# Conditioning and input projection in one block: input weights loaded and split beside the conditioning products

### What is the reference?

```python
mods = adaln(c, w_mod, b_mod)                # silu(c) @ w_mod + b_mod, six vectors of 1024; here two are needed
h = modulate(rmsnorm(x, norm1_g), shift1, scale1)
proj = h @ w_in                              # 1024 x 928: q latent 256, kv latent 128, rotary key 32, Fourier input 512
q = rmsnorm(q_lat, q_norm_g) @ w_uq
ckv = rmsnorm(kv_lat, kv_norm_g)
```

### Which lines change?

The block `modulation` is gone; its instructions are put into the engines' lists of `mixing_in`. The `w_mod` blocks lie now in buffers that are written later (`F`, `ckvT`, `kpeT`), the last two of the eight in the first two's places again; the products go to banks of `mixing_in`. The sync engine's list has the `w_mod` blocks, the first x tile and the pieces of `w_in` mixed. TensorE turns each block's rows to columns behind the next block's products, then transposes the first x tile. ScalarE rounds seven pieces ahead of modulating the first tile, VectorE splits five. The copies of the transposed cache move behind the pieces. ScalarE's six loads of cache and tables stand ahead of the silu.

```diff
-        modulation(nc, a, pers)
...
+        wm = [F[:, 4 * n:4 * n + 4, :].rearrange("p a (b c) -> p (a b) c", c=BC) for n in range(4)]
+        wm += [v[:, 0:DK * BC].rearrange("p (k c) -> p k c", c=BC) for v in (ckvT, kpeT)]
+        wm += wm[0:2]
...
         def _(sp):
...
-            load_x(0)
...
+            sp.dma_start(ident[:], a["k_ident"]).then_inc(vec_loaded, 16)
...
+            def load_block(n):
+                if n >= 6:
+                    sp.wait_ge(block_done, n - 5)
+                sp.dma_start(wm[n], w_m[:, :, n * BC:(n + 1) * BC]).then_inc(mw_loaded[n], 16)
+
+            for n in range(3):
+                load_block(n)
+                if n == 1:
+                    load_x(0)
             for i, (k, w, hi, _) in enumerate(pieces):
+                if i + 3 < NB:
+                    load_block(i + 3)
                 if i >= WR:
                     sp.wait_ge(whi_done, i - WR + 1)
                     sp.wait_ge(wlo_done, i - WR + 1)
...
         def _(act):
...
             act.dma_start(sn[:], a["k_rope_sin"].rearrange("(n p) r -> p n r", p=P)).then_inc(rows_loaded, 16)
+            act.wait_ge(vecT_copied, 1)
+            nc.scalar.activation(scol[:], vcol[:, 0:2 * DK].rearrange("p (c k) -> p c k", c=2), ACT.Silu)\
+                .then_inc(silu_done, 1)
...
+                if is_int(n) and n == 0:
+                    act.wait_ge(chain, 2)
...
             squares(0)
-            act.wait_ge(cT_done, 1)
-            nc.scalar.copy(ckvT[:, 0:PAST], sT_ps[:]).then_inc(cT_read, 1)
             for i, (k, w, hi, _) in enumerate(pieces):
-                if i == EARLY:
+                if i == 7:
                     modulate(0)
                 act.wait_ge(w_loaded[i % WR], 16 * (i // WR + 1))
                 nc.scalar.copy(hi[:, k, :], raw[i % WR][:, 0:w]).then_inc(whi_done, 1)
+            act.wait_ge(cT_done, 1)
+            nc.scalar.copy(ckvT[:, 0:PAST], sT_ps[:]).then_inc(cT_read, 1)
...
         def _(dve):
...
+            def w_rest(i):
+                k, w, hi, lo = pieces[i]
+                dve.wait_ge(whi_done, i + 1)
+                split_lo(nc.vector, lo[:, k, :], raw[i % WR][:, 0:w], hi[:, k, :]).then_inc(wlo_done, 1)
...
+            for n in range(NB):
+                if 4 <= n:
+                    w_rest(n - 4)
+                    if n == NB - 1:
+                        w_rest(4)
+                dve.wait_ge(block_done, n + 1)
+                nc.vector.tensor_copy(mrow[:, n * BC:(n + 1) * BC], mp[n % NPS][0:2, 0:BC]).then_inc(block_read, 1)
+                if n == 2:
+                    scale(0)
...
+            scaled_gain(nc.vector, Chain(dve, chain, 2, 0).link, gs1, mods, vcol, 1, 2)
+            modulate(0)
+            for i in range(5, len(pieces)):
+                w_rest(i)
             dve.wait_ge(cT_done, 2)
             nc.vector.tensor_copy(kpeT[NOPE:QK, 0:PAST], qT_ps[NOPE:QK, :]).then_inc(cT_read, 1)
-            for i, (k, w, hi, lo) in enumerate(pieces):
-                if i == EARLY:
-                    modulate(0)
-                dve.wait_ge(whi_done, i + 1)
-                split_lo(nc.vector, lo[:, k, :], raw[i % WR][:, 0:w], hi[:, k, :]).then_inc(wlo_done, 1)
...
         def _(pe):
...
+            def mods_transposed(n):
+                pe.wait_ge(block_read, n + 1)
+                for q in range(n * BC // P, (n + 1) * BC // P):
+                    last = nc.tensor.transpose(v_ps[:, 2 * q:2 * q + 2], mrow[:, q * P:(q + 1) * P], ident[0:2, 0:2])
+                return last
+
+            pe.wait_ge(vec_loaded, 96)
+            nc.tensor.transpose(v_ps[:, 0:VEC_ROWS], vrow[:], ident[0:VEC_ROWS, 0:VEC_ROWS]).then_inc(vecT_done, 1)
+            pe.wait_ge(silu_done, 1)
+            for n in range(NB):
+                pe.wait_ge(mw_loaded[n], 16)
+                for k in range(DK):
+                    last = nc.tensor.matmul(mp[n % NPS][0:2, 0:BC], scol[:, :, k], wm[n][:, k, :],
+                                            start=(k == 0), stop=(k == DK - 1))
+                last.then_inc(block_done, 1)
+                if n >= 1:
+                    mods_transposed(n - 1)
+            transpose_x(0)
+            mods_transposed(NB - 1).then_inc(modT_done, 1)
+
             pe.wait_ge(cache_loaded, 32)
...
-                if active(n, 0, NT - 1):
+                if active(n, 1, NT - 1):
                     transpose_x(n)
```

More of the change, by code:

```diff
@@ L184, in clear_semaphores @@
     sems.clear()
[L187 to L262, removed]
@@ L280, in mixing_in @@
         IN_W, HK, KQ = LATW + FW, DK // 2, QL // P
-        WR, EARLY = 4, 3
+        WR = 4
+        SEGS, BC = 2, 256
+        NB, NPS = SEGS * D // BC, 4
         raw = [sb(f"w_raw{s}", [P, IN_W]) for s in range(WR)]
@@ L305, in mixing_in @@
         HH = H // 2
+        vrow, mrow = sb("vec_rows", [VEC_ROWS, P]), sb("mod_rows", [2, SEGS * D])
+        v_ps, mp = pa_ps, [q_ps[0], q_ps[1], pf_ps, sT_ps]
         pieces = [(k, IN_W, w_hi, w_lo) for k in range(DK)] + [(k, H * QK, uq_hi, uq_lo) for k in range(KQ)]
@@ L323, in mixing_in @@
         mods, gs1, F, ckvT, kpeT, ident = (t[k] for k in ("mods", "gs1", "F", "ckvT", "kpeT", "ident"))
+        vcol, scol = t["vec_cols"], t["silu_cols"]
+        wm = [F[:, 4 * n:4 * n + 4, :].rearrange("p a (b c) -> p (a b) c", c=BC) for n in range(4)]
+        wm += [v[:, 0:DK * BC].rearrange("p (k c) -> p k c", c=BC) for v in (ckvT, kpeT)]
+        wm += wm[0:2]
+        mw_loaded = [sem(f"mod_w_loaded{n}") for n in range(NB)]
+        vec_loaded, vecT_done, vecT_copied = sem("mod_vec_loaded"), sem("mod_vecT"), sem("mod_vecT_copied")
+        silu_done, block_done, block_read = sem("mod_silu"), sem("mod_block_done"), sem("mod_block_read")
+        chain, modT_done, biased = sem("mod_chain"), sem("mod_transposed"), sem("mod_biased")
+        half_set = sem("in_neg_half")
         xp, xs = a["x_prompt"][0], a["x_sample"][0]
@@ L352, in load_x @@
                 sp.dma_start(xt[:], src).then_inc(x_loaded, 16)
-            load_x(0)
+            w_m = a["w_mod"][0].rearrange("(k p) n -> p k n", p=P)
             w_v = a["w_in"][0].rearrange("(k p) n -> p k n", p=P)
             uq_v = a["w_uq"][0].rearrange("(k p) n -> p k n", p=P)
+            sp.dma_start(ident[:], a["k_ident"]).then_inc(vec_loaded, 16)
+            rows = (("c_ctx", a["c_ctx"]), ("c", a["c"][0]), ("norm1_g", a["norm1_g"][0]),
+                    ("norm2_g", a["norm2_g"][0]), ("b_mod", a["b_mod"][0]))
+            r = 0
+            for _, src in rows:
+                n = src.shape[0] // P
+                sp.dma_start(vrow[r:r + n, :], src.rearrange("(k p) -> k p", p=P)).then_inc(vec_loaded, 16)
+                r += n
+            def load_block(n):
[6 more added lines that the diff above has]
+                    load_x(0)
             for i, (k, w, hi, _) in enumerate(pieces):
+                if i + 3 < NB:
+                    load_block(i + 3)
                 if i >= WR:
@@ L469, in rms @@
                 nc.gpsimd.tensor_tensor(rsx[:], msx[:], t["neg_half"][:], ALU.pow).then_inc(rsx_done, 1)
+            pool.wait_ge(half_set, 1)
             rms(0)
@@ L533, in modulate @@
                     split_lo(nc.vector, h_lo[:, half, :], hT[:, half, :], h_hi[:, half, :]).then_inc(hlo_done, 1)
-            scale(0)
+            def w_rest(i):
+                k, w, hi, lo = pieces[i]
+                dve.wait_ge(whi_done, i + 1)
+                split_lo(nc.vector, lo[:, k, :], raw[i % WR][:, 0:w], hi[:, k, :]).then_inc(wlo_done, 1)
+            nc.vector.memset(t["neg_half"][:], -0.5).then_inc(half_set, 1)
+            dve.wait_ge(vecT_done, 1)
+            nc.vector.tensor_copy(vcol[:], v_ps[:, 0:VEC_ROWS]).then_inc(vecT_copied, 1)
+            for n in range(NB):
[7 more added lines that the diff above has]
+                    scale(0)
+            dve.wait_ge(vecT_copied, 1)
+            dve.wait_ge(modT_done, 1)
+            bias = vcol[:, VEC_BIAS:VEC_BIAS + SEGS * DK].unsqueeze(2).to_broadcast([P, SEGS * DK, 2])
+            nc.vector.tensor_tensor(mods[:, 0:SEGS * DK, :],
+                                    v_ps[:, 0:2 * SEGS * DK].rearrange("p (q k) -> p q k", k=2), bias, ALU.add)\
+                .then_inc(biased, 1)
+            dve.wait_ge(biased, 1)
+            scaled_gain(nc.vector, Chain(dve, chain, 2, 0).link, gs1, mods, vcol, 1, 2)
+            modulate(0)
+            for i in range(5, len(pieces)):
+                w_rest(i)
             dve.wait_ge(cT_done, 2)
             nc.vector.tensor_copy(kpeT[NOPE:QK, 0:PAST], qT_ps[NOPE:QK, :]).then_inc(cT_read, 1)
-            for i, (k, w, hi, lo) in enumerate(pieces):
-                if i == EARLY:
-                    modulate(0)
-                dve.wait_ge(whi_done, i + 1)
-                split_lo(nc.vector, lo[:, k, :], raw[i % WR][:, 0:w], hi[:, k, :]).then_inc(wlo_done, 1)
             dve.wait_ge(rows_loaded, 64)
```

### What does the profiler show before the change?

One profiled execution on the slowest core, in us unless ns is written; L12 is line 12 of the kernel. 1 busy time (PEld: TensorE's weight loads), 2 busy tenths in 40 slices (PEclk: granted clock), 3 DMA queues, 4 the chain that ended last, 5 costly groups with the idle time before them and its releaser, 6 DMA issues. The chain is left out here.

```text
span 2924.8 us, 45767 instructions
## 1 busy us (share of the span) xinstructions
PE 2616.3 (89%) x13577; PEld 2108.9 (72%) x13577; DVE 1862.4 (64%) x3378; ACT 1462.2 (50%) x2628; POOL 1252.1 (43%) x1155
## 2 busy tenths in 40 slices
PE   6999698899999999999999799931699999999990
PEld 3899556477877787878787588830588888888880
DVE  2444413788888888888888433358665656566553
ACT  1444202378777787877777522220154444444432
POOL 0333300377777787877778433230012121221214
PEclk8999899799999999999999899965599999999995
DMA  6222300000000000001000223330366867767637
GB/s 209 64 69 70 123 1 18 27 21 22 26 24 22 21 25 22 22 21 29 21 21 18 88 108 109 115 104 0 98 198 152 212 167 191 188 173 205 159 99 280
DMA packets 251668, 259.02 MB, mean 89 GB/s; under 512 B 20800, under 2 KB 213552, under 8 KB 251248
## 3 DMA queue, kind: packets, MB, share of 16 engines
q1 hardware_dynamic: 230400, 207.20, 23.2%
q0 software_dynamic: 10752, 38.05, 6.2%
q10 hardware_dynamic: 10352, 11.81, 1.1%
HBM read 201.13 MB, written 56.07 MB: 88 GB/s over the span
## 5 line engine op out<-in xcount | busy, mean ns | idle before, releaser
L129 POOL TENSOR_TENSOR probT_lo<-probT,probT_hi 128x512 fp32r<-128x512 f32 x640 | 819.9, 1291 | 253.6 <-ACT probT_hi L1307 209.3
L1111 DVE TENSOR_REDUCE chunk_max<-A_ps 128x1 f32<-128x512 f32 x640 | 436.8, 684 | 150.4 <-PE A_ps L1103 137.5
L1304 ACT ACTIVATE probT<-S_ps 128x512 f32<-128x512 f32 x640 | 382.6, 598 | 196.5 <-PE S_ps L1213 163.3
L1366 DVE TENSOR_TENSOR sum_ps<-sum_ps,probT 128x512 f32<-128x512 f32 x608 | 417.6, 687 | 11.2 <-ACT probT L1304 10.0
L1307 ACT CAST probT_hi<-probT 128x512 fp32r<-128x512 f32 x640 | 397.4, 621 | 22.0 <-PE O_ps L1253 1.7
L2036 POOL DMA_INDIRECT s_acc<-ys,idx x48 | 86.0, 1791 | 517.4 <-DVE ys L2150 517.4
L1103 PE MATMUL A_ps<-k_hi,q_hi 96*128 96x512 f32 x640 | 264.0, 416 | 12.6 <-DVE k_lo L129 7.6
L1251 PE MATMUL O_ps<-probT_hi,v_hi_lo 128*128 128x512 f32 x640 | 265.9, 416 | 0.0
L1211 PE MATMUL S_ps<-q_hi,k_hi 97*128 97x512 f32 x640 | 260.6, 407 | 4.2 <-issue 2.3
L1253 PE MATMUL O_ps<-probT_lo,v_hi_lo 128*128 128x512 f32 x640 | 255.5, 399 | 1.5 <-POOL probT_lo L129 1.5
L1212 PE MATMUL S_ps<-q_lo,k_hi 96*128 96x512 f32 x640 | 256.1, 400 | 0.0
(11 more groups left out here) (343 smaller groups left out, 6027.1 us busy)
## 6 DMA issues: line engine op xcount, KB each, us to landing
w_piece<-in_w_e_gate SPq DMA_DIRECT2D x64, 512.0 KB, 6.1
w_piece<-in_w_e_up SPq DMA_DIRECT2D x64, 512.0 KB, 6.6
w_piece<-in_w_e_down SPq DMA_DIRECT2D x64, 512.0 KB, 6.4
kpeT<-in_w_mod SPq DMA_DIRECT2D x32, 512.0 KB, 3.7
s_rows<-row SPq DMA_DIRECT2D x18, 520.0 KB, 2.9
s_acc<-kpeT SPq DMA_DIRECT2D x18, 512.0 KB, 2.6
z<-s_acc SPq DMA_DIRECT2D x18, 512.0 KB, 7.1
wm<-in_w_mod SPq DMA_DIRECT2D x8, 1024.0 KB, 11.8
```

The lines of the kernel that those rows point to most:

```text
L129: return eng.tensor_tensor(lo, src, hi.bitcast(F32), ALU.subtract)
L1111: nc.vector.reduce_max(mx[:, i, c:c + 1], A_ps[s % 2][:], AX.X).then_inc(max_done, 1)
L1304: nc.scalar.activation(prob[s % RING][:], S_ps[s % 2][:], ACT.Exp, scale=SCALE).then_inc(exp_done, 1)
L1366: ins = nc.vector.tensor_tensor(sum_ps[:], sum_ps[:], prob[s % RING][:], ALU.add)
```

### How long did it take before?

| | before |
|---|---|
| median of 3 runs | 2924.41 us (2923.05 to 2927.9) |
| profiled execution, its own time | 2926.63 us |
| its span | 2924.8 us |
| TensorE busy in the span | 2616.3 us (89%) |
| VectorE, ScalarE, GpSimd busy | 1862.4, 1462.2, 1252.1 us |
| DMA rate while `w_mod` streams (7.5 to 27.5 us) | 347 to 352 GB/s |
| granted TensorE clock, 0 to 40 us / 52 to 70 us / 70 to 90 us | 1.00 / 0.57 / 1.00 |

### What was predicted before the run?

It took the chain of conditioning, then loads, splits and first tile, up to `pf_ps` as the bound. `pf_ps` 15.9 us earlier, less 1 us for DMA, gave a gain of 15 us: 2909.5 us, range 2903 to 2917.

### Did it help?

The kernel needs nearly the same time, 0.18% less.

| | before | after |
|---|---|---|
| median of 20 runs each | 2924.38 us (2919.85 to 2928.43) | 2919.08 us (2913.04 to 2923.85) |
| ratio, 95% interval | | 0.9982 [0.9975, 0.9989] |
| span of the profiled execution | 2924.8 us | 2915.7 us |
| scale `gs1` ready | 40.7 us | 50.95 us |
| first latent products (`pa_ps`) start | 62.68 us | 61.35 us |

The change gains 5.3 us by the medians, 0.18%. The two spans differ by 9.1 us, but a single execution lies anywhere in a band of about 10 us, so the medians and the place of each instruction near the start are to be trusted, not the difference of two spans.

What follows compares the result with a forecast made beforehand.

Steps and rivals of the forecast that it cites:

- the start of the latent products: First tile: the last latent products follow the tile (ready at 50.9 us) and three remaining splits, with `pf_ps` near 54.6 us.
- the six small loads: ScalarE's cache and table loads, 11.4 us, ahead of the silu: end near 13.5 us, products start about 13.8 instead of 8.41.
- From the products' start to the scale: Conditioning: products with small transposes 30.5 us, until 44.3; x transposes, last columns and scale add 3 us, 47.3.
- Its sum for the DMA: Loads during conditioning: some 11.7 MB at 350 GB/s, 33 us; last block near 39 to 41 us; 1 us taken off.
- Modulating, rounding and splitting the tile: First tile after the scale: 1.51, 0.62 and 1.46 us, together 3.6 us when VectorE is free, done at 50.9.
- the three remaining splits: `w_in` splits left after the first tile, ahead of the Fourier-input products: 1.06 us each.
- the first Fourier-input products (`pf_ps`): Their start, after the splits and last latent products: near 54.6 us, 15.9 us earlier than 70.49.
- The step from there to the end: Tile loop from `pf_ps` on: runs as before, so what moves that start moves the end.
- The way to the other side: Small loads against the `w_mod` stream hold ScalarE's queue 22 us, not 11.4: all moves 10.6 us, gain 4 us, 2920 us.

### Why was the prediction wrong?

It forecast 2909.5 us, a gain of 15 us, with a range of 2903 to 2917; 2919.08 us was measured, a gain of 5.3 us. So 9.7 us were missing.

**Main cause.** The copies of the transposed cache were moved behind the ten weight pieces, and TensorE's wait for them was left in front of the first tile's latent products, which use nothing of them. The tile's parts were ready at 54.5 us, but TensorE stood until 61.35 us, 10.1 us in all. With that wait alone put behind the products the kernel took 2911.9 us in place of 2919.1; with the late copies alone put into the kernel before it took 2930.2 us in place of 2924.5. So this wait is 7.2 of the missing 9.7 us. The step of the prediction that failed is the start of the latent products: it took that start from the tile and the splits alone and had no term for TensorE's wait for the two copies. The copies themselves are short (0.58 us on ScalarE, 0.69 on VectorE). What counted was their place in the lists, behind the last piece. The buffer of that piece came free only when VectorE had split the sixth piece, which it does behind the first tile, at about 55.5 us; so its load landed at 58.75 us.

**Step by step.** The prediction had the six small loads hold ScalarE's queue until 13.5 us and the conditioning products start at 13.8. The hold ended at 13.4 us, but the products started at 15.0: it had no term for the table load of 1.28 us that the silu brings along and that had been hidden at the start. The Trainium skill, page "ScalarE: Activation LUTs", section "What ACT_TABLE_LOAD costs", gives about 1283 ns for such a load, which the 1.28 us here agree with; it also tells of a drain of about 1380 ns, and here the silu began at 14.75 us, 0.01 us behind the load.

From the products' start to the scale it had 33.5 us; 35.9 were measured, with waits of TensorE for `w_mod` blocks of 0.9, 0.4, 0.5 and 0.2 us in the last four and with the small transposes between the blocks. Its sum for the DMA was too short: it had 350 GB/s throughout and the last block at 39 to 41 us, and took 1 us off its gain for this. TensorE waited for the last block until 45.2 us. The DMA had moved 121 GB/s from 4 to 8 us and 262 from 8 to 12, with the small loads issued first, where the kernel before reached 320 and 349; from 16 to 30 us it moved 309 to 324. In all the scale came at 50.95 us in place of 47.3, 3.6 us late. With the silu put ahead of the loads the products started 6.4 us earlier, but the scale only 2.6 us: for the most part the blocks' arrival took the rest. The Trainium skill, page "DMA: Bandwidth & Descriptors", section "Issuing engines are not separate DMA queues", says that loads from different engines' queues run on the same 16 DMA engines and interleave; the trace fits this: the load of the sine table took 27.1 us to land beside the `w_mod` stream, 10.6 us in the kernel before.

Modulating, rounding and splitting the tile was forecast at 3.6 us and took 3.6; the three remaining splits were forecast at 1.06 us each and took 3.19 together. Then came the step that failed: the latent products were to end with the splits, and the first Fourier-input products (`pf_ps`) to start at 54.6 us. They started at 68.14 us. Of the 13.5 us, 9.1 are the wait, as with the wait put behind the latent products `pf_ps` started at 59.0 us; the rest is nearly all the conditioning. Of the 9.1 us, 6.75 are the later start and 2.4 the half clock: in the 10 us pause the granted clock fell to 0.50 (1.2 of 2.4 GHz), and the 24 latent products took 6.8 us in place of 4.4. These 2.4 us rest on one traced execution of each kernel. The Trainium skill, page "TensorE: Matmul & The Clock Gate", section "Part 1: The HAM clock gate", has these two levels and no other; the rows agree, with products spaced 0.35 us at the one and 0.19 at the other.

**The step from there to the end** was wrong too, the other way: what moved `pf_ps` was to move the end by as much. `pf_ps` moved by 2.35 us and the end by 5.3. In the kernel before TensorE waited 2.67 us behind the first Fourier-input products for the normalised latents, since ScalarE had first to handle the last weight piece and the second x tile, which landed at 72.41 and 73.67 us. With the change both are done by 61.2 us and TensorE goes on at once. The prediction did not have this gain. By luck it made up for a part of what the failed steps lost: 13.5 us late at `pf_ps`, less the 2.8 gained behind it and the 1 us taken off beforehand, leaves about the 9.7 us that were missing.

**The way to the other side** that the prediction gave, a queue held for 22 us by the small loads, did not come: it was held for 11.7 us (1.75 to 13.43). Its time, 2920 us, lay near the measured one by luck, as the wait for the copies was not in it.

### What carries over to other kernels?

When work is moved back in an engine's list, look for every semaphore that it raises and at where the other engines wait for it: a copy of 0.7 us behind a late load held TensorE until 61.3 us, 6.8 us beyond the time at which the tile that it needed was ready. A wait belongs in front of the first instruction that needs it, not at the end of the stage that asked for it. And a start that moves is to be followed to the next wait of the same engine: there more can be gained, as here 2.8 us, or some of it given back.

### What did the runs show of the hardware that was not expected?

A pause of 2.82 us in front of the latent products left TensorE's granted clock at 1.00 when the wait for the copies was moved. 0.50 had been expected from the kernel before, in which the products behind a pause of 3.35 us ran at 0.50; but there TensorE had been at 0.50 already ahead of that pause. With the change, in 10.1 us of standing, it fell to 0.50.

The length of a pause does not settle this alone. Once TensorE had stopped, the clock fell after about 1.6 us with the change, 2.9 us with the silu put first, 3.1 us with the late copies alone and 3.6 us in the kernel before (in the last two cases in the pause behind the conditioning products), each in one execution. So 2.8 us of standing were enough for the fall in one execution and not in others, and the full clock of the kernel with the wait moved may be luck.
